# Front of a two-block model: another order of the weight tiles, the squares summed on VectorE, the modulation in pieces of 128 rows by eight tiles

## The edit

- Tile order: a table maps position to tile, so that small tiles stand between the later full ones, in both projections; the three last GLA positions stay small. Semaphore counts follow positions; the convolution's VectorE part comes one position later, and some scans and scalings move by a position or two.
- The squares of the 8 channel blocks are added on VectorE alone (7 adds of 128x1040, of which GpSimd had four); the product that sums them over channels stands after two channel blocks of tile 1 instead of four. ScalarE's split of tile 2 comes ahead of the square root.
- The modulation goes by pieces: 128 rows by eight column tiles, one VectorE instruction of 128x1024 each, 48 in all (16 beside the GLA projection, 32 beside RWKV; 14 and 34 tiles before). A piece is loaded with rows of 512 bytes, where a tile had rows of 4 KB. Early pieces have 3 slots, late ones 5 (4 and 4 before).
- The load of weight tile 4 and one more piece are issued ahead of SyncE's wait for the masked low ranks.
- The matrix `up` moves to a part of another tile that is free at that time.

```diff
+ORDER_G = [0, 1, 2, 3, 7, 4, 8, 5, 9, 6, 10, 11, 12]
+ORDER_R = [0, 1, 2, 3, 4, 9, 5, 10, 6, 11, 7, 8, 12, 13]
...
-        sp.dma_start(self.raw[:, s % 3].rearrange("p k c -> p (k c)"), self.weights[s]).then_inc(self.loaded[s % 3], 16)
+        sp.dma_start(self.raw[:, s % 3].rearrange("p k c -> p (k c)"), self.weights[self.order[s]]).then_inc(self.loaded[s % 3], 16)
...
+        CONVS = [n for n in range(NT_G) if 1 <= ORDER_G[n] < 9]
+        GATES = [n for n in range(NT_G) if ORDER_G[n] >= 9]
...
-            return modulation.group(s) if s < FULL_G else ()
...
+            return modulation.pieces(s) if s < NT_G else ()
...
-                if s == 3:
+                if s == 4:
...
+            w.split_high(act, 2)
...
-                if s - 2 >= 1 and is_conv(s - 2):
+                if s - 1 in CONVS:
+                    weigh(s - 1)
+                if s - 1 in GATES:
+                    gate(s - 1)
+                if s - 2 in CONVS:
                     shape(s - 2)
-                if is_conv(s - 1):
-                    weigh(s - 1)
-                if 9 <= s - 2 < NT_G:
-                    gate(s - 2)
...
-                if s == 8:
+                if s == 9:
...
-            for n in range(3):
-                pool.wait_ge(squared, n + 2)
-                if n:
-                    pool.wait_ge(pool_added, n)
-                pool.tensor_tensor(square[:, 0], square[:, 0], square[:, n + 1], ALU.add).then_inc(pool_added, 1)
-            pool.wait_ge(pool_added, 3)
-            pool.wait_ge(dve_added, 1)
-            pool.tensor_tensor(square[:, 0], square[:, 0], square[:, 4], ALU.add).then_inc(pool_added, 1)
...
+            def add_squares(k, to, other):
+
+                dve.wait_ge(squared, k)
+                dve.tensor_tensor(square[:, to], square[:, to], square[:, other], ALU.add).then_inc(dve_added, 1)
+
             for k in range(1, KD):
                 low_part(k)
-                if k == 6:
-                    dve.wait_ge(squared, 6)
-                    dve.tensor_tensor(square[:, 4], square[:, 4], square[:, 5], ALU.add).then_inc(dve_added, 1)
+                if k == 2:
+                    add_squares(2, 0, 1)
+                elif k == 4:
+                    add_squares(4, 2, 3)
+                elif k == 6:
+                    add_squares(6, 4, 5)
             w.split_low(dve, 1)
-            dve.wait_ge(squared, KD)
-            dve.tensor_tensor(square[:, 6], square[:, 6], square[:, 1], ALU.add).then_inc(dve_added, 1)
+            dve.wait_ge(dve_added, 3)
+            dve.tensor_tensor(square[:, 0], square[:, 0], square[:, 2], ALU.add).then_inc(dve_added, 1)
+            add_squares(KD, 6, 1)
+            dve.wait_ge(dve_added, 5)
+            dve.tensor_tensor(square[:, 0], square[:, 0], square[:, 4], ALU.add).then_inc(dve_added, 1)
+            w.split_low(dve, 2)
             dve.wait_ge(c_made, 1)
             modulation.add(dve, 0)
-            w.split_low(dve, 2)
...
+                if s - 2 in CONVS:
+                    conv(s - 2)
                 if 3 <= s < 5:
                     least_of(2 * s - 6)
-                if s < FULL_G:
+                if s < NT_G:
                     modulation.add(dve, s)
...
-                if is_conv(s - 1):
-                    conv(s - 1)
                 if 3 <= s < 5:
                     least_of(2 * s - 5)
-                if s == 6:
+                if s == 7:
                     dve.wait_ge(summed, 2)
                     dve.tensor_tensor(to_end, to_end, logs[:, :, 0:S], ALU.subtract).then_inc(suffix, 1)
-                if s == 10:
-                    dve.wait_ge(shaped, 8)
+                if s == 9:
+                    dve.wait_ge(shaped, convs_before(ORDER_G.index(8)) + 1)
                     dve.tensor_scalar(zw[:, 0:2], zw[:, 0:2], 0.125, None, ALU.mult).then_inc(q_scaled, 1)
-                if 10 <= s < 14:
-                    window_sum(s - 10)
+                if 8 <= s < 12:
+                    window_sum(s - 8)
...
-                if k != 4:
+                if k != 2:
                     return
                 pe.wait_ge(const_loaded, 16)
-                pe.wait_ge(pool_added, 4)
-                pe.wait_ge(dve_added, 2)
+                pe.wait_ge(dve_added, 6)
...
-    BESIDE_ATTENTION, BESIDE_RWKV = [2, 2, 2, 2, 2, 4, 0], [4, 4, 4, 2, 4, 2, 4, 2, 4, 2, 2, 0, 0, 0]
-    EARLY, PARTS = sum(BESIDE_ATTENTION), 8
+    BESIDE_ATTENTION, BESIDE_RWKV = [2] + [1] * 3 + [2, 2] + [1] * 7, [2, 3, 3, 3, 3, 2, 3, 2, 3, 2, 3, 3, 0, 0]
+    EARLY, EARLY_SLOTS, LATE_SLOTS = sum(BESIDE_ATTENTION), 3, 5
     ENDS = np.cumsum([0] + BESIDE_ATTENTION + BESIDE_RWKV).tolist()
...
+        self.parts = ctx.enter_context(core.nc.sbuf_tensor("ada_parts", [P, 2, KD, P], F32))
+        self.early_slots = [rows[:, n, 0:KD * P].rearrange("p (a t) -> p a t", t=P) for n in range(self.EARLY_SLOTS)]
...
+    def load(self, sp, m):
+        dst, loaded, before, count = self.slot(m)
         if before:
-            sp.wait_ge(self.step, self.summed_with(n - 4))
-        sp.dma_start(dst, self.dram_ada[n]).then_inc(loaded, 16)
-
-    def group(self, g):
...
+    def add(self, dve, beside):
+        for m in self.pieces(beside):
+            g, k = divmod(m, KD)
+            weights, loaded, before, _ = self.slot(m)
+            dve.wait_ge(loaded, 16 * (before + 1))
+            if k == 0:
+                if g >= 2:
+                    dve.wait_ge(self.summed, g - 1)
+                dve.tensor_scalar(self.part(m), weights, self.c[:, 0:1], None, ALU.mult).then_inc(self.step, 1)
+            else:
+                dve.wait_ge(self.step, m)
+                dve.scalar_tensor_tensor(self.part(m), weights, self.c[:, k:k + 1], self.part(m), ALU.mult, ALU.add
+                                         ).then_inc(self.step, 1)
+
+    def product(self, pe, g):
+        pe.wait_ge(self.step, (g + 1) * KD)
+        for a in range(KD):
+            ins = pe.matmul(self.sums[:, g * KD + a:g * KD + a + 1], self.parts[:, g % 2, a], cst(self.core, "ones")[:, 0:1],
+                            start=True, stop=True)
+        ins.then_inc(self.summed, 1)
+
+    def products_after(self, pe, beside):
+
+        for m in self.pieces(beside):
+            if m % KD == KD - 1:
+                self.product(pe, m // KD)
...
+            modulation.product(pe, 0)
             gla_norms(0)
+            modulation.product(pe, 1)
             for s in range(NT_R):
                 if s == 1:
                     gla_norms(1)
                 if s >= 2:
                     pe.wait_ge(drained, s - 1)
                 w.products(pe, s, acc, xn_hi, xn_lo, range(3) if full(s) else (2,))
-                for n in range(modulation.EARLY) if s == 0 else mods(s - 1):
-                    modulation.product(pe, n)
+                if s:
+                    modulation.products_after(pe, NT_G + s - 1)
                 if 6 <= s < 6 + HEAD_PAIRS:
                     key_norms(s - 6)
-            for n in mods(NT_R - 1):
-                modulation.product(pe, n)
+            modulation.products_after(pe, NT_G + NT_R - 1)
...
-                    w = Weights(core, weights, "wr", dram["w_rwkv"])
+                    w = Weights(core, weights, "wr", dram["w_rwkv"], ORDER_R)
```

More of the change, by code:

```diff
@@ L192, with __init__ @@
     HALF = KD // 2
-    def __init__(self, core, ctx, name, weights):
-        nc, self.weights, self.n = core.nc, weights, weights.shape[0]
+    def __init__(self, core, ctx, name, weights, order):
+        nc, self.weights, self.order, self.n = core.nc, weights, order, weights.shape[0]
         self.raw = ctx.enter_context(nc.sbuf_tensor(f"{name}_raw", [P, 3, KD, P], F32))
@@ L280, in gla_project @@
         sem = lambda name: core.sem(f"gp_{name}")
-        vec_loaded, const_loaded, c_made, hi_made, lo_made, squared, pool_added, dve_added, sums_made, rooted, recip = (
-            sem(x) for x in ("vec_loaded", "const_loaded", "c_made", "hi_made", "lo_made", "squared", "pool_added",
-                             "dve_added", "sums_made", "rooted", "recip"))
+        vec_loaded, const_loaded, c_made, hi_made, lo_made, squared, dve_added, sums_made, rooted, recip = (
+            sem(x) for x in ("vec_loaded", "const_loaded", "c_made", "hi_made", "lo_made", "squared", "dve_added", "sums_made", "rooted", "recip"))
         stream_loaded = [sem(f"stream_loaded{k}") for k in range(KD)]
@@ L299, in gla_project, with full, convs_before, blocks @@
         SQUARE_AT = list(range(7)) + [1]
+        CONVS = [n for n in range(NT_G) if 1 <= ORDER_G[n] < 9]
+        GATES = [n for n in range(NT_G) if ORDER_G[n] >= 9]
         sums_of_rest = acc[:, 0, 2, WB * HB:WB * HB + rest]
         def mods(s):
-            return modulation.group(s) if s < FULL_G else ()
[L306 to L319, removed]
+            return modulation.pieces(s) if s < NT_G else ()
+        def full(n):
+            return ORDER_G[n] < FULL_G
+        def convs_before(n):
+            return sum(m < n for m in CONVS)
```

(161 more changed lines are left out.)

15 lines of the change are left out of this document (7 added, 8 removed).

## The program it belongs to

```python
def first_block(x, p, ...):
    xn = rms_norm(h, norm_mix_pre[i])
    z = xn @ w_in[i]                      # RWKV columns, then GLA columns
    z_rwkv, z_gla = z[..., :RWKV_IN_WIDTH], z[..., RWKV_IN_WIDTH:]
    z_rwkv = z_rwkv + rwkv_mu[i] * (centred_shift(z_rwkv) - z_rwkv)
    y_rwkv = rwkv7_mixer(z_rwkv, ...)
    y_gla = gla_mixer(z_gla, ...)         # silu(3-tap conv(qkv)), gates, decays, scan
    ...                                   # out projection, FFN, gated embedding

def second_block(x, c, ada_w, ada_b, ...):
    c_act = jax.nn.silu(c)
    mod = c_act @ ada_w[i] + ada_b[i]     # 1,024 x 6,144
    sh_m, sc_m, g_m, sh_f, sc_f, g_f = jnp.split(mod, N_ADA, axis=-1)
    ...                                   # modulated conv mixer and FFN
```

## Where the time went without the edit

| | |
|---|---|
| median of 3 runs | 991.76 us (988.23 to 993.44) |
| profiled execution | 991.75 us; span of its slowest core 990.0 us (cores 973.8 to 990.0) |
| busy: TensorE / VectorE / ScalarE / GpSimd | 854.7 / 583.3 / 346.8 / 185.6 us |
| TensorE's waits in `gla_project` from 40 us on, for VectorE | 17.0 us in 4 (draining PSUM), 7.8 us in 1 (gate decays) |
| TensorE's waits in `rwkv_project` for VectorE | 0.7 us |

### One profiled run, no edit

One profiled execution on the slowest core, in us unless ns is written; L12 is line 12 of the kernel. 1 busy time (PEld: TensorE's weight loads), 2 busy tenths in 40 slices (PEclk: granted clock), 3 DMA queues, 4 the chain that ended last, 5 costly groups with the idle time before them and its releaser, 6 DMA issues. The chain is left out here.

```text
span 990.0 us, 25695 instructions; the slowest of 8 cores (973.8 to 990.0 us)
## 1 busy us (share of the span) xinstructions
PE 854.7 (86%) x11084; PEld 802.2 (81%) x11084; DVE 583.3 (59%) x1220; ACT 346.8 (35%) x794; POOL 185.6 (19%) x207
## 2 busy tenths in 40 slices
PE   4886967579999977399999998499999879999997
PEld 3776967479999963389888887389999879989996
DVE  4768666746998978445766775712220136733376
ACT  6426774641213228232333331241000240331165
POOL 3100001000222233644664540010000020000000
PEclk9987989879999979576989999699999989999999
DMA  8434310224545510100000000798878958978992
GB/s 260 149 83 153 114 57 1 73 94 149 213 159 169 204 31 0 39 3 3 4 4 4 4 5 4 247 368 271 300 262 262 322 177 253 320 264 298 249 263 76
DMA packets 69684, 146.27 MB, mean 148 GB/s; under 512 B 4738, under 2 KB 38274, under 8 KB 69572
## 3 DMA queue, kind: packets, MB, share of 16 engines
q1 hardware_dynamic: 69572, 144.63, 45.2%
HBM read 144.08 MB, written 0.52 MB: 146 GB/s over the span
## 5 line engine op out<-in xcount | busy, mean ns | idle before, releaser
L2524 PE MATMUL be_ps<-be_x,be_raw 128*128 128x130 f32 (+2 forms) x1792 | 205.0, 276 | 4.3 <-ACT be_x L2646 3.9
L2524 PEld LDWEIGHTS be_ps<-be_x,be_raw 128*128 128x128 f32 x1792 | 203.5, 192 | 5.5 <-issue 3.3
L243 PE MATMUL gp_acc<-xn_hi,wg_high 128*128 128x390 f32 (+1 forms) x216 | 56.3, 347 | 34.7 <-DVE gp_work L256 17.0
L243 PEld LDWEIGHTS gp_acc<-xn_hi,wg_high 128*128 128x128 f32 x216 | 41.0, 212 | 39.0 <-DVE gp_work L256 18.0
L243 PE MATMUL rp_acc<-xn_hi,wr_high 128*128 128x390 f32 (+1 forms) x256 | 62.4, 336 | 0.7 <-DVE rp_edge L256 0.7
L1221 POOL TENSOR_TENSOR mixer<-rp_edge 128x256 f32<-128x256 f32 (+1 forms) x22 | 29.1, 1339 | 178.9 <-DVE rp_edge L256 178.9
L243 PE MATMUL rp_acc<-xn_lo,wr_high 128*128 128x390 f32 (+1 forms) x256 | 60.5, 329 | 0.0
L243 PE MATMUL rp_acc<-xn_hi,wr_low 128*128 128x390 f32 (+1 forms) x256 | 60.2, 327 | 0.0
L2686 ACT ACTIVATE be_gate<-be_gate_in 128x130 f32<-128x130 f32 (+1 forms) x44 | 15.7, 357 | 123.5 <-DVE be_gate_in L2843 123.4
L1836 PE MATMUL rw_ps<-rw_mx,rw_xt 64*64 64x32 f32 x1280 | 48.9, 228 | 6.2 <-DVE rw_mx L2127 5.1
L243 PE MATMUL gp_acc<-xn_lo,wg_high 128*128 128x390 f32 (+1 forms) x216 | 53.9, 335 | 0.0
(11 more groups left out here) (360 smaller groups left out, 1794.3 us busy)
## 6 DMA issues: line engine op xcount, KB each, us to landing
be_raw<-in_ffn_gate SPq DMA_DIRECT2D x44, 512.0 KB, 5.7
be_raw<-in_ffn_up SPq DMA_DIRECT2D x44, 512.0 KB, 5.9
be_raw<-in_ffn_down SPq DMA_DIRECT2D x38, 512.0 KB, 7.1
ada<-in_ada SPq DMA_DIRECT2D x34, 512.0 KB, 6.2
be_raw<-in_conv_in SPq DMA_DIRECT2D x24, 512.0 KB, 5.3
rows<-in_ada SPq DMA_DIRECT2D x14, 512.0 KB, 6.9
wr_raw<-in_w_rwkv SPq DMA_DIRECT2D x14, 512.0 KB, 6.5
wg_raw<-in_w_gla SPq DMA_DIRECT2D x13, 512.0 KB, 7.0
```

Source lines behind the costliest of these rows:

```text
L243: mm = pe.matmul(acc[:, s % 2, b, 0:(last - first) * HB], part[:, s % 2, k], x[:, k, first * HB:last * HB], start=(k == 0 and part is self ...
L2524: mm = pe.matmul(bank(n, columns), raw[:, piece % R, at * P:(at + 1) * P], x_of(k), start=(k == 0), stop=(k == len(tiles) - 1))
```

## Timing with the edit

Faster: a run takes 1.4% less time than it did.

The changed kernel took 976.26 us (median of 4 runs, 973.89 to 977.29), the kernel before 990.0 us on the same chip (985.42 to 993.44). The ratio is 0.9858, 95% interval 0.9828 to 0.9888: 14 us less (990.0 x 0.0142), where 21 were forecast. The profiled execution took 976.9 us, its slowest core spanned 975.1 us.

The account below looks back on a forecast made before the run. It took TensorE's stalls on VectorE in the GLA projection, within the first 160 us, as the bound. Norm 6, load 7 and small tiles 8 us sum to about 21 us, from 991.8 to 971 us, range 958 to 983.

Parts of the forecast that it names:

- The norm: Ahead of GLA tile 2: adds off GpSimd, earlier channel sums and reciprocal shorten the 5.58 us wait; tile 1 earlier; 6 us.
- The held load: At the decays: `ada` load issued behind the mask wait held VectorE 8.63 us, TensorE lost 7.80; moving it ahead gains 7 us.
- The small tiles between full ones: End of GLA projection: small tiles starve TensorE, 7.87 of 15 us idle; between full tiles their splits hide; 8 us net.
- RWKV: Beside the RWKV projection, the modulation change relieves VectorE where TensorE sets the pace: 0 to 2 us.
- The rival, short rows that delay every load: 512-byte rows delay x, weights and pieces, 2 to 3 us in 13 positions; about 998 us; 0.05 for slower.

## Looking back

### Why the direction was right and the gain smaller than forecast

The main cause of the 14 us is the norm: tile 2 of the GLA projection starts 7 us earlier, because the squares are summed sooner and the channel sums and the splits of tile 2 stand earlier, and TensorE no longer waits 5.58 us ahead of it and then runs it at the low clock. With this place alone put back, the recurrence starts 9.7 us later, of the 11.9 us that the whole change brings there. The parts do not add: put back one at a time, norm, load wait, tile order and modulation cost 9.7, 2.3, -0.7 and 4.2 us, 15.5 together. What the two kernels differ by beyond the recurrence's start is within the spread of the cores. That the time of 976.26 us lies so near the forecast 971 is partly luck: the 8 us of the tile order did not come and some 5 us were given back in a place that the forecast left out, while the norm and RWKV brought more than was put on them.

- **The norm, forecast at 6 us: right mechanism, undersized.** The reciprocal and tile 2 each moved 6.9 us on the profiled core. The forecast left out the clock behind the wait: with the norm put back, three matmuls took 1.07 us there at a granted clock of 0.50, and 0.64 us at 1.00 in the changed kernel; tile 2 took 13.8 us instead of 11.7, and the place was worth 8.7 us at the end of the projection. Three parts share it, each put back alone: four of the six adds off GpSimd (six, not the seven of the list of changes) 2.7 us, channel sums two blocks earlier 3.1 us, splits of tile 2 ahead of the square roots 2.2 us. With GpSimd's adds back, three instructions of VectorE took 7.68 us again. GpSimd's part matches the Trainium skill, "SBUF — State Buffer", section "Who interferes with whom": a VectorE instruction with two SBUF inputs contends with a GpSimd instruction that reads SBUF. The trace agrees, 7.7 us for three against 1.30 us for one.
- **The held load, forecast at 7 us: right cause, about 5 us.** With SyncE's wait put back ahead of the load of tile 4, VectorE waited 7.21 us for its piece and TensorE 3.57 us at the second decay unit; the end of the projection came 5.3 us later, the recurrence 2.3 us. That measures the wait in the changed kernel, not the old 7.80 us: the low ranks that SyncE waits for are ready some 10 us earlier there (the first load behind the wait was issued at 53.33 us, at 63.65 in the kernel before), so less of the old stall can return.
- **The small tiles between full ones, forecast at 8 us net: this step failed.** With the old order put back and all else changed, the GLA scan starts 1.0 us later and the RWKV recurrence no later. The forecast read the 15 us from 145 us on as alike to the 15 us before them, in which TensorE idled 7.87 us; it idled 3.55 us there (kernel before):

```profile
145.00:160.00 15.00, 11.45 (x68) 11.15 (x68) 10.46 (x15) 9.90 (x17) 3.44 (x1) 0.75 0.06 23
```

  And the waits moved more than they went: 11.4 us in three waits for drains at the small tiles became 9.5 us in four (1.69, 2.88, 3.50 and 1.43 us). The small tiles do not hide the splits: behind a full tile they leave TensorE only 3 us of work, in which ScalarE and VectorE must split a tile and drain the full one. The timeline of the changed kernel:

```profile
112.23 1.12 ACT L224 CAST wg_high<-wg_raw 128x512 fp32r<-128x512 f32 x2
...
113.33 1.29 DVE L232 TENSOR_TENSOR wg_low<-wg_raw,wg_high 128x512 fp32r<-128x512 f32 x2
114.54 0.96 DVE L256 TENSOR_TENSOR gp_work<-gp_acc,by_token 128x780 f32<-128x780 f32 x1
115.42 0.41 DVE L258 TENSOR_TENSOR gp_work<-gp_acc,by_token 128x260 f32<-128x260 f32 x1
...
115.89 0.74 PE L245 MATMUL gp_acc<-xn_hi,wg_high 128*128 128x390 f32 x3 [2.88 <-DVE gp_work L258]
```

  Cast, subtraction and drain in a row took 3.6 us (112.23 to 115.83), and began late because ScalarE was still at a convolution. TensorE had finished its small tile and waited 2.88 us. Twenty microseconds on, GpSimd came in between:

```profile
129.65 3.47 POOL L458 TENSOR_TENSOR mixer<-mixer,gp_work 128x1536 f32<-128x1536 f32 x1 [80.05 <-ACT gp_work L449]
...
130.11 4.16 DVE L232 TENSOR_TENSOR wg_low<-wg_raw,wg_high 128x512 fp32r<-128x512 f32 x2 [2.40 <-ACT wg_high L224]
...
135.54 0.58 PE L245 MATMUL gp_acc<-xn_hi,wg_high 128*128 128x260 f32 x1 [3.50 <-DVE gp_work L258]
```

  Two subtractions took 4.16 us instead of 1.29, and TensorE waited 3.50 us. At the last product the order is still worth 3.1 us, but two modulation pieces and the last drains then hold the scan back:

```profile
146.97 1.27 DVE L1089 SCALAR_TENSOR_TENSOR ada_parts<-rows,c,ada_parts 128x1024 f32<-128x1024 f32 x1
148.16 0.42 DVE L497 TENSOR_TENSOR rows<-gp_acc,by_token 128x256 f32<-128x256 f32 x1
...
149.33 0.66 PE L644 MATMUL gs_ps_k<-const,mixer 128*128 128x128 f32 x2 [3.66 <-PEq L267]
```

  TensorE's last product started at 145.39 us, and the scan waited 3.66 us; with the old order it waited 1.2 us. With the modulation by tiles, which puts no pieces there, the scan followed the start of the last product by 1.5 us (146.4 - 144.9), against 3.5 in the changed kernel (149.2 - 145.7).
- **Left out of the forecast: the early sums of the modulation.** They stood behind tile 0 of the RWKV projection and now stand ahead of it, where TensorE has nothing else and runs at the low clock (granted 0.50 from 201 to 210 us):

```profile
201.08 3.54 PE L1095 MATMUL ada_sums<-const,ada_parts 128*128 128x1 f32 x16 [1.65 <-PEq L696]
...
206.33 3.41 PE L1095 MATMUL ada_sums<-const,ada_parts 128*128 128x1 f32 x16
...
209.60 1.21 PE L245 MATMUL rp_acc<-xn_hi,wr_high 128*128 128x390 f32 x3
```

  Entered 12 us earlier than before, the stage has its tile 0 only 5.6 us earlier on the profiled core. With both groups moved behind tile 0 the recurrence starts 5.2 us earlier still: that part of the gain was given back.
- **RWKV, forecast at 0 to 2 us: undersized, at about 4 us.** With the early sums behind tile 0 in both, the stretch from the start of the RWKV projection to the recurrence took 190.6 us in the kernel before and 186.6 us with pieces and the new order. The forecast knew 0.7 us of waits for VectorE there; it left out one of 2.29 us for the modulation, which is gone in the changed kernel (kernel before):

```profile
353.74 0.81 PE L1102 MATMUL ada_sums<-const,ada_part 128*128 128x1 f32 x4 [2.29 <-DVE ada_part L1098]
```

  With tile pairs in place of pieces, under the new order, the stretch took 198.4 us, and VectorE waited 13.7 us for loads (15.7 in the kernel before, 6.9 in the changed one). Which share is the loads' and which the number of instructions was not separated.
- **The rival, short rows that delay every load: it did not come.** A load of 512 KB of `ada` beside the GLA projection landed after 7.1 us (median) with 512-byte rows, 6.9 with 4 KB rows. This agrees with the Trainium skill, "DMA: Bandwidth & Descriptors", section "Specifications", which gives 512 bytes as the least transfer at line rate. Blocks of x landed after 12.4 us, 12.1 before. The weight tiles of the GLA projection did land later, after 8.4 us against 7.0, and why is not shown; but from 9 to 165 us ScalarE waited only 0.5 us for them (7.5 before) and VectorE for no piece (8.6 before).

### What to carry to other kernels

A wait of TensorE can cost its length and then the low clock behind it (here 2 us behind a wait of 5.58 us, nothing behind one of 0.81), so sum the chain that ends it, part by part; here three parts of 2 to 3 us each lay in one row. Work that is short for TensorE but not for the engines that prepare it does not hide their chain: compare the short tile's 3 us with cast, subtraction and drain, 3.6 us, before putting it between long ones. Small matmuls that nothing on the critical path waits for did better behind a long tile than ahead of the first one of a stage: the recurrence started 5.2 us earlier.

### What the runs showed of the hardware that was not expected

The 16 early sums (32 entries of the trace) cost 7.0 us in two groups ahead of tile 0, where TensorE had little else and the granted clock was 0.50 (3.54 and 3.41 us), but 3.96 us together directly behind a tile, at 0.90. VectorE's two subtractions beside one GpSimd product of 3.47 us took 4.16 us instead of 1.29: the loss, 2.87 us, is nearly the 3.01 us for which the product ran beside them (130.11 to 133.12 us).
